# Weight loads of a two-layer encoder trunk: from strided rows of five arrays to one stream laid out in the order of use

### Which function is being tuned?

```
for i in range(DEPTH):
    h = rmsnorm(x, g_norm[i, 0])
    x = x + 0.5 * swiglu(h, w_ff_gate[i, 0], w_ff_up[i, 0], w_ff_down[i, 0])
    u = rmsnorm(x, g_norm[i, 1]) @ w_in[i]
    y = concatenate([rms_normalize(attention), rms_normalize(conv), rms_normalize(short conv)])
    x = x + (y * g_grp[i]) @ w_out[i]
    h = rmsnorm(x, g_norm[i, 2])
    x = x + 0.5 * swiglu(h, w_ff_gate[i, 1], w_ff_up[i, 1], w_ff_down[i, 1])
```

### Which lines change?

On the host all weights are written into one flat array `in_stream` in the order in which the units are used: unit after unit, half after half, and within a half partition after partition, so that each partition's part of a half is one run of 4096 / 2 floats = 8 KB (4 KB for the half-sized down unit). The kernel's five weight arguments become one. Slots, their contents, the two halves, the semaphores and all waits stay. A half that took two DMAs now takes one, so `LANDED` counts 16 per use of a slot throughout, and the loads are 160 in place of 172.

```diff
+STREAM_AT = []
+STREAM = 0
+for _n in range(UNITS):
+    STREAM_AT.append([STREAM + q * P * half_size(_n) for q in range(2)])
+    STREAM += 2 * P * half_size(_n)
...
-        def unit_loads(n):
...
-                    elif j < WIDE_UNITS - 1:
-                        c = (j // 2) * WIDE
-                        loads.append([(d, (gate_v, up_v)[j % 2][i // 2, i % 2, :, k, c:c + WIDE])])
...
+        def unit_load(n, q):
+            size, start_at = half_size(n), STREAM_AT[n][q]
+            return slot(n)[:, q * size:(q + 1) * size], stream[start_at:start_at + P * size].rearrange("(p c) -> p c", p=P)
...
-            LANDED.append([before[q] + 16 * len(unit_loads(n)[q]) for q in range(2)])
+            LANDED.append([16 * (n // RAW_SLOTS + 1)] * 2)
...
-                for q, parts in enumerate(unit_loads(n)):
-                    for dst, src in parts:
-                        sp.dma_start(dst, src).then_inc(landed[n % RAW_SLOTS][q], 16)
+                for q in range(2):
+                    sp.dma_start(*unit_load(n, q)).then_inc(landed[n % RAW_SLOTS][q], 16)
...
+    weights = np.empty(STREAM, np.float32)
+    for n in range(UNITS):
+        for q in range(2):
+            size, at = P * half_size(n), STREAM_AT[n][q]
+            weights[at:at + size] = half(n, q).reshape(-1)
```

More of the change, by code:

```diff
@@ L105, in block_tiles, with place, half_size, encoder_trunk @@
     return 4 if b < BLOCKS - 1 else FT - 4 * (BLOCKS - 1)
-def encoder_trunk(nc, x_a_in, x_b_in, par_in, w_gate, w_up, w_down, w_in, w_out, g_final, out):
+def place(n):
+    for f in range(4):
+        if UF[f] <= n < UF[f] + FFN_UNITS:
+            kind, j = FFN_ORDER[f][n - UF[f]]
+            return kind, f, j
+    for m in range(2):
+        if UM[m] <= n < UM[m] + MIX_UNITS:
+            j = n - UM[m]
+            return ("in", m, j) if j < IN_UNITS else ("out", m, j - IN_UNITS)
+def half_size(n):
+    kind, _, j = place(n)
+    return UNIT // 2 if kind != "down" else block_tiles(j) // 2 * D
+STREAM_AT = []
[3 more added lines that the diff above has]
+    STREAM += 2 * P * half_size(_n)
+def encoder_trunk(nc, x_a_in, x_b_in, par_in, stream, g_final, out):
     with ExitStack() as ctx:
@@ L358, in encoder_trunk @@
         LANDED = []
         for n in range(UNITS):
-            before = LANDED[n - RAW_SLOTS] if n >= RAW_SLOTS else [0, 0]
-            LANDED.append([before[q] + 16 * len(unit_loads(n)[q]) for q in range(2)])
+            LANDED.append([16 * (n // RAW_SLOTS + 1)] * 2)
         def rows(m):
@@ L1481, with tiles, half @@
     none = np.zeros((CHUNK, D), x.dtype)
-    weights = {"w_gate": w_ff_gate, "w_up": w_ff_up, "w_down": w_ff_down, "w_in": w_in, "w_out": w_out,
-               "g_final": g_final}
-    weights = {f"in_{k}": np.ascontiguousarray(a) for k, a in weights.items()}
+    def tiles(a):
+        return np.asarray(a).reshape(-1, P, np.asarray(a).shape[-1]).transpose(1, 0, 2)
+    def half(n, q):
+        kind, i, j = place(n)
+        if kind == "wide":
+            k = slice(4 * q, 4 * q + 4)
+            gate, up = (tiles(np.asarray(a)[i // 2, i % 2])[:, k] for a in (w_ff_gate, w_ff_up))
+            if j < WIDE_UNITS - 1:
+                return (gate, up)[j % 2][:, :, (j // 2) * WIDE:(j // 2 + 1) * WIDE]
+            return np.concatenate([a[:, :, (BLOCKS - 1) * WIDE:] for a in (gate, up)], axis=2)
+        if kind == "in":
+            w = tiles(np.asarray(w_in)[i])[:, 4 * q:4 * q + 4]
+            return np.concatenate([w[:, :, c:c + n_c] for c, n_c in IN_COLS[j]], axis=2)
+        if kind == "down":
+            t = block_tiles(j) // 2
+            return tiles(np.asarray(w_ff_down)[i // 2, i % 2])[:, 4 * j + q * t:4 * j + (q + 1) * t]
+        return tiles(np.asarray(w_out)[i])[:, OUT_TILES[j][2 * q]:OUT_TILES[j][2 * q] + 2]
+    weights = np.empty(STREAM, np.float32)
[3 more added lines that the diff above has]
+            weights[at:at + size] = half(n, q).reshape(-1)
+    weights = {"in_stream": weights, "in_g_final": np.ascontiguousarray(g_final)}
     maps = []
@@ L1498 @@
     args = [nc.dram_tensor(f"in_{n}", maps[0][f"in_{n}"].shape, F32, kind="ExternalInput").ap()
-            for n in ("x_a", "x_b", "par", "w_gate", "w_up", "w_down", "w_in", "w_out", "g_final")]
+            for n in ("x_a", "x_b", "par", "stream", "g_final")]
     args.append(nc.dram_tensor("out", (CHUNK, D), F32, kind="ExternalOutput").ap())
```

### What did one profiled run look like?

The page is one execution under the profiler, slowest core; times in us unless marked ns, Lnnn a source line. Parts: engine busy times, 40 slices in busy tenths (PEclk is TensorE's granted clock), DMA queues, the critical chain, the costliest instruction groups (busy, mean ns, idle before and its releaser), DMA issues.

```text
span 614.8 us, 6006 instructions; the slowest of 8 cores (600.1 to 614.8 us)
## 1 busy us (share of the span) xinstructions
PE 577.9 (94%) x2325; PEld 413.8 (67%) x2325; DVE 409.5 (67%) x436; ACT 323.9 (53%) x324; POOL 19.4 (3%) x45
## 2 busy tenths in 40 slices
PE   2999999999989978999999999999999798999985
PEld 2888888778867644888888788888864332537351
DVE  3598765764377887787787589779716525477472
ACT  3866646453274471856656296577511423365451
POOL 0000000000011003000000000000000010000000
PEclk9999999999989979888888888889999988999998
DMA  8999999758896956899999999999999989899980
GB/s 221 318 301 313 308 317 266 215 112 220 227 257 189 263 157 160 248 311 301 325 323 268 315 312 313 308 309 322 320 311 322 312 278 253 237 319 308 309 276 17
DMA packets 76092, 165.40 MB, mean 269 GB/s; under 512 B 2848, under 2 KB 15264, under 8 KB 76064
## 3 DMA queue, kind: packets, MB, share of 16 engines
q1 hardware_dynamic: 75904, 164.62, 88.6%
q10 hardware_dynamic: 160, 0.39, 0.4%
HBM read 164.74 MB, written 0.26 MB: 268 GB/s over the span
## 4 chain that ended last, share of the span: by engine, by line
PE 85%; DVE 4%; DMA 4%; SPq 3%; ACT 2%; issue 1%; POOL 0%; DVEq 0%; POOLq 0%; ACTq 0%
PE bank L1131 15%; PE bank L1133 15%; PE bank L1132 15%; PE bank L1206 10%; PE bank L1137 7%; PE bank L1138 7%; PE bank L1408 5%; SPq L413 3%; PE bank L1109 3%; DMA w_raw<-in_w_down 2%; PE bank L1283 2%; DMA w_raw<-in_w_gate 2%; PE bank L1166 2%; PE bank L1169 2%; PE bank L1172 1%; ACT w_hi L517 1%
## 5 line engine op out<-in xcount | busy, mean ns | idle before, releaser
L798 DVE TENSOR_TENSOR w_low<-w_raw,w_hi 128x2048 fp32r<-128x2048 f32 (+1 forms) x126 | 276.8, 2237 | 85.8 <-ACT w_hi L517 85.7
L517 ACT CAST w_hi<-w_raw 128x2048 fp32r<-128x2048 f32 (+1 forms) x126 | 229.4, 1866 | 85.6 <-PE bank L1133 31.4
L1131 PE MATMUL bank<-w_hi,xh 128*128 128x512 f32 x256 | 107.5, 420 | 0.0
L1132 PE MATMUL bank<-w_low,xh 128*128 128x512 f32 x256 | 105.9, 414 | 0.0
L1133 PE MATMUL bank<-w_hi,xl 128*128 128x512 f32 x256 | 105.8, 413 | 0.0
L1137 PE MATMUL bank<-w_hi,xs 128*128 128x512 f32 (+1 forms) x152 | 59.0, 390 | 0.8 <-DVE w_low L798 0.8
L1133 PEld LDWEIGHTS bank<-w_hi,xl 128*128 128x128 f32 x256 | 52.3, 204 | 10.9
L1131 PEld LDWEIGHTS bank<-w_hi,xh 128*128 128x128 f32 x256 | 52.4, 205 | 10.7 <-issue 0.2
L1132 PEld LDWEIGHTS bank<-w_low,xh 128*128 128x128 f32 x256 | 52.4, 205 | 10.2
L1138 PE MATMUL bank<-w_low,xs 128*128 128x512 f32 (+1 forms) x152 | 58.0, 384 | 0.0
L1131 PE MATMUL bank<-w_hi,acth 128*128 128x512 f32 x132 | 54.5, 413 | 1.1 <-DVE t_b L874 1.1
(11 more groups left out here) (167 smaller groups left out, 531.9 us busy)
## 6 DMA issues: line engine op xcount, KB each, us to landing
w_raw<-in_w_gate SPq DMA_DIRECT2D x40, 1024.0 KB, 13.2
w_raw<-in_w_up SPq DMA_DIRECT2D x40, 1024.0 KB, 14.7
w_raw<-in_w_down SPq DMA_DIRECT2D x40, 1024.0 KB, 14.1
w_raw<-in_w_in SPq DMA_DIRECT2D x12, 1024.0 KB, 12.0
w_raw<-in_w_out SPq DMA_DIRECT2D x8, 1024.0 KB, 14.5
w_raw<-in_w_gate SPq DMA_DIRECT2D x8, 512.0 KB, 10.8
w_raw<-in_w_up SPq DMA_DIRECT2D x8, 512.0 KB, 12.8
w_raw<-in_w_down SPq DMA_DIRECT2D x8, 512.0 KB, 13.7
```

What stands on the lines that cost most here:

```text
L517: nc.scalar.copy(hi[:, i % HI_SLOTS, e], raw[n % RAW_SLOTS][:, e]).then_inc(hi_ready, 1)
L798: nc.vector.tensor_tensor(low[n % RAW_SLOTS][:, e], raw[n % RAW_SLOTS][:, e], hi[:, i % HI_SLOTS, e].bitcast(F32), ALU.subtract).then_inc( ...
L1131: nc.tensor.matmul(o, high, wh, start=first, stop=False)
L1132: nc.tensor.matmul(o, high, wl, start=False, stop=False)
```

### How long did it take before?

| what | value |
|---|---|
| median of 3 runs | 610.94 us (608.49 to 616.09) |
| span of the profiled execution, slowest core (core 3) | 614.8 us |
| its own time, the highest of the three runs | 616.09 us |
| spans of the 8 cores in it | 600.1 to 614.8 us |
| TensorE busy on core 3 | 577.9 us, 94% of the span |
| weight traffic of one core | 164.6 MB in 172 DMAs |
| DMA packets of the weight queue | 75904 |

### What did the forecast say?

The prediction took TensorE and the DMA queue as both nearly full, with late loads in feed-forward 2. Gains of 11.2 + 1.5 + 0.2 = 13 us off the 610.94 median gave 598 us, range 592 to 609.

### Faster or slower?

The kernel now needs 2.9% less time.

Five launches of the changed kernel had a median of 595.16 us, the kernel before 614.92. In some launches of either kernel a group of cores gets a lower TensorE clock and takes longer, so the most disturbed launches are left out of the ratio, and the times of the experiments are those of a profiled launch in which all cores kept a mean clock of 0.97 or more, else the spans of the cores that did. The ratio is 0.971, 95% interval 0.963 to 0.979: 2.9% faster. Some of that may be clock and not loads: of the kernel before only the profiled launch here, 616.09 us, has its clocks on record, and its core 3 had 0.930. The slowest core with an ordinary clock went from 607.2 to 593.2 us, by 2.3%, and on the chip of experiment 1 the kernel before took 606.03 us in a launch with all cores at 0.97 or more. Forecast were 598 us and a range of 592 to 609.

What follows compares the result with a forecast made beforehand.

Steps and rivals of the forecast that it cites:

- Streams and packets: Weight queue, whole kernel: other engines' streams unchanged; some 23,500 packets in place of 75,904.
- The two terms that the prediction names: Weight queue's packet count: about 160 x 128 data packets and 160 x 16 for semaphores.
- The rate: Full stretches of wide loads: 331 to 341 GB/s with 8 KB runs, 336 taken, against 313 before.
- The price of a packet: Full weight queue: fixed part of 11.4 ns per packet, from 2 KB at 313 and 4 KB at 331 GB/s.
- Feed-forward 2: At full clock it takes 96 to 98 us, like feed-forward 1; 11.2 us gained at 336 GB/s.
- the 11.9 us: Core 4: feed-forward 2 longer than feed-forward 1 by this, from TensorE's waits for loads and partly a clock of 0.95.
- The count of arrears against slots: Feed-forward 1 and 2: queue falls 23.4 us behind TensorE, filled slots cover 11.5; at 336 GB/s 12.2 behind, 0.7 lost.
- The end and the start: Wait before feed-forward 3's last down units gone, 1.5 us; first half lands sooner at the start, 0.2 us.
- The memory is the bound, not the packet: Full queue: shared memory caps it, 322 GB/s, 607 to 608 us; chance 0.23 together with runs cut up again.
- The clock takes it: Feed-forward 1 and 2: low clock makes TensorE the bound; 614 us, or 609 where only some stretches are met; chance 0.15.
- Slower by layout: Weight loads: engines walking at even distances collide in memory, 300 GB/s, 628 us; chance 0.07.
- It doesn't do what it says: Weight queue: 8 KB runs cut into 2 KB pieces again, packets as before, 611 us; chance 0.23 together with memory-bound.

Runs made afterwards that it cites:

- experiment 1: Changed kernel with each half laid out tile after tile in its solid megabyte, so runs are 2 KB: 607.13 us; kernel before on that chip 606.03.
- The loads alone: All computation left out, only SyncE's load queue runs; from solid blocks, mean spans were 495.1 us with 8 KB runs and 526.1 with 2 KB.
- experiment 6: Changed kernel with 1 KB runs in solid blocks, on a chip with low clocks: median 645.71 us, 5 over the kernel before there.
- experiment 3: Changed kernel with each unit in one load, 16 KB runs, in place of two halves: cores that kept their clock ended at 594.7 to 599.4 us.
- experiments 7 to 11: Computation left out: 8 KB solid, 2 KB solid, loads of kernel before, 8 KB at 11 KB distance, old runs in solid blocks: 495.1, 526.1, 523.6, 495.4, 521.1 us.
- experiment 5: Changed kernel with a 3 KB gap behind each 8 KB run, so runs lie 11 KB apart: median 639.53 us; kernel before on that chip 640.63.

### Why the prediction came out as it did

**Streams and packets.** 23,488 packets where some 23,500 were expected. (The two terms that the prediction names add up to 23,040; it left the rest unnamed.)

**The rate.** Forecast 331 to 341 GB/s with 336 in the middle; measured 326 to 337 beside wide units, with two cores below 331 and a mean of 333, and 335 to 342 beside down units, mean 339. The price of a packet, the step on which all hangs, was 11.4 ns. The loads alone, where all eight cores read within 319 to 321 and 341 to 342 GB/s, give less: 16 x 2048 / 319.5 = 102.6 ns at 2 KB and 383.9 at 8 KB (341.4 GB/s), a fixed part of (4 x 102.6 - 383.9) / 3 = 8.8 ns and 46.9 for each KB. By that 1 KB runs would move 294 GB/s, and experiment 6 read 289 to 301; 16 KB runs 345, and experiment 3 had a mean of 342. Beside the computation the fixed part can't be read as closely: 4 KB moved 333 GB/s beside wide units and 325 beside down units, and an error of 1% in a rate is an error of 2 ns. The 11.4 came from such a pair, 313 and 331, whose runs also differed in their place in memory. It was too large by some 3 ns, and the forecast was saved by taking the middle between no further gain and the full price.

The Trainium skill, page "DMA: Bandwidth & Descriptors", section "Why small descriptors are slow (HBM only)", puts some 3 cycles on each packet beside one for 32 bytes; an estimate from that figure has 341 GB/s fall to 330 at 2 KB runs. The loads alone fell to 319 with every core loading, so the measured price is about twice that.

**Feed-forward 2.** Expected 96 to 98 us, measured 97.0. The prediction counts the clock as a part of the 11.9 us, since core 4 had 0.95 over that stretch. The trace of the kernel before speaks against it: cores 1 and 7 had a clock of 1.00 there and still took 108.0 and 105.6 us. Busy time and rate of each from the end of feed-forward 1 to the end of feed-forward 2, and TensorE's waits for `h_a` on core 1:

```profile
340.14:448.13 107.99, 96.31 (x428) 76.84 (x426) 81.55 (x51) 66.68 (x48) 0.73 (x2) 1.00 0.98 308
337.57:443.13 105.56, 96.32 (x428) 76.83 (x426) 81.48 (x51) 66.96 (x48) 0.73 (x2) 1.00 1.00 316
PE bank L1109 <- DVE h_a L865: 9.4, 5, 3.5
```

Core 1 waits 9.4 us for `h_a` where core 4 waits 6.6. The slower clock of core 4 took time out of its waits and hardly lengthened the stretch: with a share of 0.98 or more on all three cores, the length follows the rate, 108.0 us at 308 GB/s, 108.4 at 307 and 105.6 at 316. So late loads explain nearly all of the 11.4 us gained there. A small part may be due to the solid blocks and the merged loads (107.0 us before, 105.4 in experiment 1).

The count of arrears against slots holds roughly. Done in the same way for core 7 of the kernel before (22.6 us of arrears at 314 and 332 GB/s, some 9 of loss), for 4 KB (some 15, and 0 to 2 of loss) and for five slots (11.0 at 338 GB/s, and 3.4 of loss, with 5.7 us for the missing slot), the reserve is an estimated 13 to 15 us, where the prediction had 11.5. By the prediction's own count 0.7 us of loss would be left at 336 GB/s; with this reserve nothing is. That 1% in the rate moves the arrears by 2 us says how far such a count can be trusted.

**The end and the start.** Expected 1.5 us at the end, measured 2.3 behind mixer 1 on core 4 and 1.4 on core 0; 0.2 at the start, where the first matmul begins 1.6 us apart from core to core in one launch, more than any gain.

**The size as a whole.** On core 4 the forecast was 594 us of span, measured 589.9, a gain of 17.3 us for 13 expected; the mean gain of the six cores, 12.4, is near the 13. The 1.0 us in mixer 1 and 2.0 before feed-forward 1 weren't in the sum, and other cores have them the other way round: on core 0 feed-forward 1 begins at 241.39 us before and at 243.02 after, and mixer 1 takes 57.4 and 57.9 us. So they are spread between cores and launches, not shown to be a gain. The time of 598 us was 3 too high although the gain was about right, for the 13 us were taken off a median of three launches of which at least one had cores at a clock of 0.93; off the lowest, 608.49, they make 595.5.

**The rivals.** *The memory is the bound, not the packet* fell as it was put: 2 KB runs in solid blocks lost 6% against 8 KB alone, and 4 to 5% beside the computation. What caps the queue near 341 GB/s at long runs is open (experiments 7 to 11). The Trainium skill's share of about 358 GB/s for a core with a loading neighbour (page "HBM Reference", section "Specifications (TRN2)") was reached by none of these runs, 345 being the highest of any core in a full stretch of 50 us. *The clock takes it* is real and stood outside the comparison: on the chip of experiment 5, 8 KB runs at a distance of 11 KB took 639.53 us and the kernel before 640.63, which can't be told apart. *Slower by layout* fell: 8 KB and 11 KB distances give the same rate. *It doesn't do what it says* fell with the count of packets.

### What carries over to other kernels?

When a DMA queue is full, compare what it moves in stretches with short and with long runs in the same trace: that gives the price of the packets, roughly (here 11.4 ns for 8.8 measured), and from it what longer runs could give. Here 4 KB runs brought nearly all of the time and 8 KB the rest; the order in memory was worth half a percent of the loading, read without the computation. Such a gain reaches the time only where the queue is the slower side, so count the arrears against TensorE and the slots that cover them. Before a part of a loss is put down to the clock, look for a core that kept its clock: here it had lost as much.

### What was not expected of the hardware?

The price of short runs is about the same with the chip computing or idle: 320 against 333 to 339 GB/s, and 319 against 341, for 2 and 8 KB. And two chips ran the same kernel before at 606 (the fastest of seven launches) and at 640 us (all seven): on the second, six cores had a mean granted clock of 0.87 to 0.90, and a kernel that loads at 335 to 339 GB/s where its queue is full was no faster on it.
